# A hybrid decoder layer on eight cores: residual rows of the first feed-forward norm loaded on GpSimd's queue, diagonal masks one item later, the last output projection behind half of the last block's items

### What is the reference?

```python
h = rmsnorm(x, pre_norm_mix) * (1 + sc1) + sh1
cq, ckv, kpe, rq, rk, rv, rg = split(h @ w_in)           # one input projection
y_mla = rmsnorm(mla_group(cq, ckv, kpe, ...), mla_out_norm)  # 8 heads, causal softmax, width 512
y_ret = retention_group(rq, rk, rv, rg, ...)             # chunks of 128, width 512
mix = concatenate([y_mla, y_ret]) @ w_out                # 1024 x 1024
x = x + g1 * rmsnorm(mix, post_norm_mix)
h = rmsnorm(x, pre_norm_ffn) * (1 + sc2) + sh2
f = (silu(h @ w_gate) * (h @ w_up)) @ w_down             # 1024 -> 2816 -> 1024
x = x + g2 * rmsnorm(f, post_norm_ffn)
```

### Which lines change?

The plan has three edits. `a_plan` holds the output projection of stage 6 (run in stage 7) back with six "pause" units, each of which weighs as much as 16 of its matmuls and does nothing; the four statistics come before the first pause, the sum of them before the second, the four scalings after the second. The mask of item i-1 becomes a step "M" of its own behind "E" of item i, where it was done by VectorE at "E" of its own item; in VectorE's order it therefore comes behind the fill placed after item i-1. And the four loads of xa for the first feed-forward block are issued by GpSimd, with a semaphore name of their own; the later 28 stay on SyncE's queue.

```diff
 def cost(u):
-    return {"kg": 512, "qn": 512, "qpe": 512, "oproj": 512, "opre": 1024}.get(u[0], 0)
+    return {"kg": 512, "qn": 512, "qpe": 512, "oproj": 512, "opre": 1024, "pause": 8192}.get(u[0], 0)
...
     def place(u):
+        if u[0] == "pause":
+            return
...
                 fill = weave(outproj(si - 1), nq + loads)
+                if si == 7:
+                    u = [x for x in outproj(6) if x]
+                    fill = loads + u[:4] + [("pause",)] + u[4:5] + [("pause",)] + u[5:9] + [("pause",)] * 4 + u[9:]
...
             p.append(("S", i, sbank))
+        if i == len(ITEMS):
+            p.append(("M", i - 1))
         if i >= LAG:
...
         if i < len(ITEMS):
             p.append(("E", i, sbank[0]))
+            if i:
+                p.append(("M", i - 1))
...
         elif kind == "fq":
-            act.wait_ge(*G["xa_in"].at(i))
+            act.wait_ge(*G["xa_in" if n else "xa_in0"].at(i))
...
-        elif kind == "E":
-            i, bks = a
+        elif kind == "M":
+            i, = a
...
+        elif kind == "xal" and a[0] == 0:
+            _, j = a
+            if j > 0:
+                pool.wait_ge(*G["xn2"].at(j - 1))
+            else:
+                pool.wait_ge(*G["pv"].at(LAST[4]))
+            pool.wait_ge(*G[f"x1_out{j % 2}"].at((0, j)))
+            pool.dma(m.xa, dr["x1"][(ORDER[0] * 4 + j) * 128:(ORDER[0] * 4 + j + 1) * 128, :]).then_inc(*G["xa_in0"].up(j, 16))
...
-        elif kind == "xal":
+        elif kind == "xal" and a[0] > 0:
             n, j = a
             i = n * 4 + j
-            if i > 0:
-                sp.wait_ge(*G["xn2"].at(i - 1))
-            else:
-                sp.wait_ge(*G["pv"].at(LAST[4]))
+            sp.wait_ge(*G["xn2"].at(i - 1))
             sp.wait_ge(*G[f"x1_out{j % 2}"].at((n, j)))
```

### What does the profiler show before the change?

How to read it: one execution, slowest core, us unless ns; L and a number is a source line. 1 busy time by engine, 2 the same in 40 slices (tenths; PEclk the granted TensorE clock), 3 DMA queues, 4 the chain that set the end, 5 groups by cost and what they waited for, 6 DMA issues and landing times.

```text
span 1990.2 us, 38489 instructions; the slowest of 8 cores (1976.7 to 1990.2 us)
## 1 busy us (share of the span) xinstructions
PE 1841.2 (93%) x13056; PEld 938.7 (47%) x13056; DVE 865.6 (43%) x2004; ACT 973.3 (49%) x1549; POOL 440.0 (22%) x706
## 2 busy tenths in 40 slices
PE   0679999989999999998778999999999999999998
PEld 0345555545555555554444444444444444444443
DVE  0457776776243446655666232222222222222222
ACT  2567766579999999886751212121221212121111
POOL 1446665621112122323333200000000000000000
PEclk9989999999999999998989999999999999999999
DMA  8666884423143434476554532121212212120201
GB/s 277 128 138 149 170 178 113 121 54 92 54 96 86 99 97 110 110 158 154 144 181 151 183 115 56 59 74 44 89 48 85 64 64 69 38 95 22 85 1 64
DMA packets 124934, 204.73 MB, mean 103 GB/s; under 512 B 71480, under 2 KB 84120, under 8 KB 120984
## 3 DMA queue, kind: packets, MB, share of 16 engines
q1 hardware_dynamic: 117952, 161.61, 27.7%
q0 software_dynamic: 5648, 40.18, 11.3%
q10 hardware_dynamic: 1144, 0.48, 0.1%
HBM read 170.61 MB, written 53.84 MB: 113 GB/s over the span
## 4 chain that ended last, share of the span: by engine, by line
PE 77%; ACT 7%; DMA 5%; issue 4%; DVE 4%; POOL 1%; SPq 0%; ACTq 0%; DVEq 0%; POOLq 0%
PE banks L110 76%; ACT PT L116 6%; DMA trif<-tri 2%; DMA x_scr<-xt 1%; PE banks L113 1%; DVE PT L119 1%; DMA xa<-x_scr 0%; DVE mixt L127 0%; DMA g_scr<-gp 0%; DVE ybs L136 0%; ACT xn L116 0%; DMA bb<-b_ada 0%; SPq L145 0%; POOL rqk L119 0%; ACTq L145 0%
## 5 line engine op out<-in xcount | busy, mean ns | idle before, releaser
L116 ACT ACTIVATE PT<-banks 128x1024 bf16<-128x1024 f32 (+2 forms) x588 | 504.8, 909 | 74.4 <-PE banks L110 69.9
L110 PE MATMUL banks<-Q,KT 96*128 96x512 bf16 (+3 forms) x1152 | 333.1, 366 | 28.7 <-ACT PT L116 20.9
L116 ACT ACTIVATE sgt<-banks 128x512 bf16<-128x512 f32 x176 | 105.2, 598 | 474.9 <-PE banks L110 474.9
L110 PE MATMUL banks<-h2T,Wg 128*128 128x512 bf16 x1408 | 332.6, 379 | 0.1
L110 PE MATMUL banks<-h2T,Wu 128*128 128x512 bf16 x1408 | 332.6, 379 | 0.0
L119 DVE TENSOR_TENSOR h1T<-banks,sgt 128x512 bf16<-128x512 f32 x176 | 121.8, 692 | 426.4 <-PE banks L110 426.2
L110 PE MATMUL banks<-Wd,h1T 128*128 128x512 bf16 x1408 | 305.2, 379 | 0.0
L110 PE MATMUL banks<-W,hT 128*128 128x512 bf16 (+2 forms) x1280 | 266.5, 358 | 3.8 <-ACT cqn L116 2.3
L110 PEld LDWEIGHTS banks<-V,PT 128*128 128x128 bf16 x4070 | 200.9, 98 | 139.0 <-issue 25.7
L110 PE MATMUL banks<-V,PT 128*128 128x65 bf16 x4070 | 222.3, 194 | 12.1 <-DVE PT L119 11.1
L110 PEld LDWEIGHTS banks<-h2T,Wu 128*128 128x128 bf16 x1408 | 137.8, 98 | 166.1
(11 more groups left out here) (171 smaller groups left out, 1813.4 us busy)
## 6 DMA issues: line engine op xcount, KB each, us to landing
xt<-x SPq DMA_DIRECT2D x64, 512.0 KB, 4.4
x_scr<-xt SPq DMA_DIRECT2D x32, 512.0 KB, 2.8
xa<-x_scr SPq DMA_DIRECT2D x32, 512.0 KB, 3.7
xb<-x_scr SPq DMA_DIRECT2D x32, 512.0 KB, 3.3
out<-xb SPq DMA_DIRECT2D x31, 512.0 KB, 2.6
waf<-w_ada SPq DMA_DIRECT2D x4, 2048.0 KB, 27.4
wadab<-w_ada POOLq DMA_DIRECT2D x8, 1024.0 KB, 9.7
wdb_scr<-wd POOLq DMA_DIRECT2D x5, 1024.0 KB, 14.2
```

What stands on the lines that cost most here:

```text
L110: return self.e.matmul(out, lhsT=lhsT, rhs=rhs, start=start, stop=stop, **kw)
L116: return self.e.activation(out=out, in_=in_, func=func, **kw)
```

### How long did it take before?

| what | before |
|---|---|
| median time of three executions | 1994.86 us |
| time of the profiled execution, and its span | 1992.06 us, 1990.2 us |
| spans of the eight cores | 1976.7 to 1990.2 us |
| TensorE busy (share of the span) | 1841.2 us (93%) |
| ScalarE, VectorE, GpSimd busy | 973.3, 865.6, 440.0 us |
| chain that ended last: TensorE, ScalarE, DMA, VectorE | 77%, 7%, 5%, 4% |
| TensorE busy in 1140 to 1160 us, inside the feed-forward | 20.00 of 20 us |
| TensorE busy in 900 to 1000 us (stages 5 and 6) | 82.74 of 100 us |
| TensorE busy in 1000 to 1060 us (stages 6 and 7, and the first feed-forward steps) | 43.87 of 60 us |

### What did the forecast say?

TensorE was taken to bound the kernel, though not where the change acts. Gains of 6 (pauses) + 4 (xa loads) + 1 (masks) = 11 us of 1994.9 gave 1984 us, in a range of 1975 to 1993 us.

### Did it help?

Run time went up by 1.0%.

The changed kernel takes 2016.06 us (median) against 1994.92 us for the kernel before, timed on the same chips: a ratio of 1.0102 with a 95% interval of 1.0084 to 1.0121. It is slower by about 21 us, where 11 us less were forecast. (All ratios leave out executions in which the cores of a die had a lower granted clock, here one of 2213.93 us at 0.87 to 0.88, while the medians in us count them, so that a ratio can lie a little off the quotient of two medians.) The spans of the eight cores went from 1976.7 to 1990.2 us to 2006.3 to 2014.5 us, so every core is slower.

The account below looks back on a forecast made before the run.

Parts of the forecast that it names:

- forecast 1 us gained: Later masks: VectorE finishes fill before waiting for an exponential; of TensorE's 9.6 us of mask waits, 1 us is gained.
- behind 1.4 us of fill: On VectorE, each mask done one item later was taken to stand behind 1.4 us of fill, so waits may shrink or grow.
- waits in the short blocks: Part of the strongest slower way: masks behind the fill hold up value matmuls in short blocks; the 9.6 us doubles.
- the strongest way to a slower kernel: Mask waits (9.6 us) and xa waits (8.1 us) double while 6 us are gained: about 2007 us; slower has 0.08.
- forecast 6 us gained: Pauses, last block: about eleven items fill most of TensorE's 7.57 us wait; 6 us gained, about one from the clock.
- TensorE's wait of 7.57 us for the scaled attention rows: At the start of the last block TensorE stands still 7.57 us; items held by the pauses were to fill most of it.
- the forecast of waits for VectorE in its place: Last block: 64 matmuls squeezed into the last nine items; part of what is saved turns into waits for busy VectorE.
- the 1 us counted as gained from the clock: Last block: about one of the pauses' 6 us was to come from a clock that falls less.
- forecast 4 us gained: xa loads on GpSimd's queue no longer stand behind SyncE's stores and waits; half of ScalarE's 8.1 us counted: 4 us.
- ScalarE's 8.1 us of waits for these loads: The xa loads made ScalarE wait 8.1 us, with its exponentials standing behind that; half was counted as gained.
- The feared queue behind 1 MB weight loads: Part of the strongest slower way: xa loads behind weight loads on GpSimd's queue hold up ScalarE; the 8.1 us doubles.
- TensorE was not the bound where the change acts: TensorE bounds the kernel but not where the change acts; it was busy 0.35 us of 7 at the last block's start.

### Why was the prediction wrong?

The main cause of the measured 1.0102 is eight masks. With them alone moved one item later the kernel took 2020.2 us (1.0131); with them at their own items and the 136 other masks later it took 1993.59 us (0.9991), and the kernel before takes 1994.9 us. The eight are the masks of the last item of each stage. Moved by one item, each falls behind all the work that the plan places after that item, and TensorE stood 3.65 us or more for it at the end of seven stages. The changed kernel with every mask at its own item again took 1988.18 us (0.9953).

**The masks: forecast 1 us gained, measured 23 us lost (all masks later, alone: 2018.54 us, 1.0110).** This is the step that failed. The forecast priced every mask alike, "behind 1.4 us of fill", a figure that none of its rows gives, and looked for waits in the short blocks. The fill is not spread evenly: whatever a stage has left is placed behind its last item, and that holds the norm of the last projected tile with its wait for GpSimd. So at the end of stage 1 the last mask started 4.80 us after the mask before it, where the two together had taken 0.67 us. In the changed kernel TensorE waited 3.65 to 5.04 us at the end of each of seven stages (27.8 us in sum on one core), in long blocks as in short ones, and the granted clock fell to 0.61 in 5 us around such a wait. Of the 24.3 us that the span of the slowest core grew, 15.1 us are idle time of TensorE, and 9.2 us are matmuls that took longer, at a mean granted clock of 0.979 in place of 0.985. In the stages that follow, the time grew by 5.3, 7.2 and 4.9 us (stages 2, 3 and 4, with all masks later, alone) and by 5.6 us in the feed-forward. Waits of value matmuls for masks behind fill were named as part of the strongest way to a slower kernel, at 2007 us, and slower had a chance of 0.08; place and size of these waits were both wrong. The diff and the plan's code held what was needed: at each move in an in-order queue, the question is what stands between the old and the new place where most stands there.

**The pauses (the last output projection held back behind items): forecast 6 us gained, measured 0 (alone: 1995.0 us, 1.0004, interval 0.9991 to 1.0018).** TensorE's wait of 7.57 us for the scaled attention rows did vanish as said, and the forecast of waits for VectorE in its place was right in kind. Their size was not foreseen: TensorE's idle time in the 40 us of the stage fell from 11.2 to 9.3 us only, since six waits for VectorE of 7.8 us in sum are left, with the masks of the moved items in the same VectorE queue as the statistics and scalings (busy for 8.46 us of 10 there). And the 1 us counted as gained from the clock came with the other sign: the clock was 0.50 over the first 10 us with and without the pauses, and 0.92 in place of 0.99 over the 30 us behind them.

**The xa loads (on GpSimd's queue): forecast 4 us gained, measured 10 us (alone: 1984.82 us, 0.9952, interval 0.9934 to 0.9969).** The mechanism was right, and the size was half: the forecast counted half of ScalarE's 8.1 us of waits for these loads as won, but all of these waits went, and stage 5 shrank by 8.5 us (69.9 to 61.4). The feared queue behind 1 MB weight loads did not come, as the second load was issued just ahead of the weights next to it (910.09 us before 910.70 us), and none made ScalarE wait. The Trainium skill, in "DMA: Bandwidth & Descriptors", section "Issuing engines are not separate DMA queues", says that issuing on several engines only saves the time that the sequencer takes to issue. The trace differs from that here: issuing the first load took 0.38 us, but in SyncE's list the loads stood behind other loads, transposes and what these waited for, and on the other queue the first and the fourth left 7.9 and 9.9 us earlier.

**The parts together.** The ratios of the three parts, each made alone, multiply to 0.9952 x 1.0004 x 1.0110 = 1.0065, and 1.0102 (1.0084 to 1.0121) was measured. That would be some 7 us lost in combination, but each of the four ratios is only known to 0.0014 to 0.0020, so this is hardly clear of the noise. The traces by stage have it in two places. The loads shortened stage 5 by 8.5 us with the masks at their own items and by 3.5 us with the masks late (68.9 to 65.4). The pauses lengthened stage 7 by 1.3 us alone and by 3.3 us with the masks late (40.3 to 43.6). An explanation that is only argued: with the masks late and the loads on SyncE's queue, part of ScalarE's wait for xa was hidden by the other waits (3.5 us of it between 880 and 990 us, where the kernel before had 6.1 us on the same core), so less was left for the loads to win; in stage 7 late masks and scalings meet in one queue.

**What the forecast did get right:** the two waits it picked for the pauses and the loads (7.57 and 8.1 us) both went away, and TensorE was not the bound where the change acts.

### What carries over to other kernels?

When an instruction is moved in an in-order queue, do not price the move by what usually stands between the old and the new place, but by the worst place: the ends of stages, where a scheduler dumps what is left, are looked at first. A wait that goes away is worth only as much as the engine behind it has room for: filling TensorE's wait of 7.57 us for VectorE with work that needs VectorE too, at a granted clock of 0.50, gave nothing here (1.0004). And three changes sent as one hid a gain of 0.5% under a loss of 1.1%; timed alone, the good one is seen at once.

### What did the runs show of the hardware?

A mask of 256 columns takes 0.29 us, but in the changed kernel the last mask of stage 1 (core 5) took 1.35 us, from 657.00 to 658.35 us. GpSimd was then in the first of two additions, which ran from 656.57 to 658.21 us:

```profile
656.57 1.64 POOL L119 TENSOR_TENSOR xt<-xt,mixt 128x512 f32<-128x512 f32 x1 [1.00 <-DVE mixt L127]
```

The Trainium skill, in "SBUF — State Buffer", section "SBUF: two separate sides", has VectorE instructions with two SBUF inputs and GpSimd instructions that read SBUF share a pair of ports as an exclusive lock, held for a whole instruction. The trace agrees with it to 0.15 us: the mask ended 0.14 us after the addition, where a mask that began only then would have ended 0.29 us after it. On this core the late masks of stages 1 to 5 each took 1.35 us beside such an addition, and those of stages 6 and 7, of 128 columns, 0.92 us.

So about 1.1 us of each wait in the long blocks is put down to this collision; this is worked out from the trace, and no run shows it by itself. At the end of stage 1 it came about because the late mask fell behind the scalings that set off GpSimd's additions. The kernel before has such collisions too, in other places: a mask at 620.27 us on core 5 took 1.35 us, and TensorE waited 0.49 us for it.
